# First step of an eight-core decoder trunk: groups in the order in which their inputs arrive, a tile in two column halves, and two more kinds of groups ahead of the gates

## The edit

It acts on the first chunk of the first half alone (f = 0, c = 0).

- Ahead of the first activations TensorE runs 44 matmuls of 512 columns on a zeroed tile, into bank 7.
- The second tile's activations are loaded in two halves of 256 columns; the weights of cc and ch are issued ahead of the first half, those of gc between the halves. The gates' weights (wab) are issued behind the weights of cb and of the next xr.
- TensorE does xr, cc and ch of tile 0, then the first column halves of the three for tile 1, gc of tile 0, its first half of tile 1, the four second halves, and then cb and the next chunk's xr, both of which stood behind the gates before.
- ScalarE empties the next chunk's xr ahead of the gates' tanh (it did so behind the second exp), and VectorE empties cb right behind the second tile of ch.

```diff
--- before.py
+++ after.py
@@ -19,6 +19,7 @@
 EPS = 1e-5
 NPAR = 21
 NF = 2 * DEPTH
+NWARM = 44
 NSLOT = 8
 NXV = 5
 PW = 1024
@@ -116,15 +117,22 @@
     out = []
     for f in range(NF):
         n = NT[f % 2]
-        out += [("xr", f, 0, t) for t in range(n)]
+        if f:
+            out += [("xr", f, 0, t) for t in range(n)]
         for c in range(NCH):
-            out += [("cc", f, c, t) for t in range(n)]
-            out += [(k, f, c, t) for k in ("ch", "gc") for t in range(n)]
+            if f or c:
+                out += [("cc", f, c, t) for t in range(n)]
+                out += [(k, f, c, t) for k in ("ch", "gc") for t in range(n)]
+            else:
+                out += [(k, 0, 0, t) for t in range(n) for k in ("xr", "cc", "ch")]
+                out += [(k, 0, 0, t) for k in ("gc", "cb") for t in range(n)]
+                out += [("xr", 0, 1, t) for t in range(n)]
             out += [(k, f, c, t) for t in range(n) for k in ("ga", "gx")]
             if projected(f, c):
                 out.append(("o", f - 1, c, 0))
-            out += [("cb", f, c, t) for t in range(n)]
-            if c < NCH - 1:
+            if f or c:
+                out += [("cb", f, c, t) for t in range(n)]
+            if (f or c) and c < NCH - 1:
                 out += [("xr", f, c + 1, t) for t in range(n)]
             out += [("gr", f, c, t) for t in range(n)]
         for j in range(NCH):
@@ -187,7 +195,7 @@
 
     "g_zero", "g_xh", "g_uh", "g_xr", "g_u",
 
-    "d_par", "d_tail", "d_wab", "d_tr0", "d_tr1", "d_wo", "d_st", "d_so", "d_gb",
+    "d_par", "d_x1b", "d_tail", "d_wab", "d_tr0", "d_tr1", "d_wo", "d_st", "d_so", "d_gb",
 ] + ["d_w%d" % i for i in range(NSLOT)] + ["d_x%d" % i for i in range(5)] + [
     "d_ld%d" % i for i in range(NXV)] + ["d_sv%d" % i for i in range(NXV)]
 
@@ -293,6 +301,37 @@
                                    src[:, k, o + col:o + col + N], start=(k == 0), stop=(k == NCH - 1))
                 ins.then_inc(S["p_" + kind], 1)
 
+            def part(kind, z):
+
+                s = weights(kind, 0, 0)
+                bk = bank(kind, 0, 0, 1)
+                for k in range(NCH):
+                    ins = e.matmul(ps[:, bk, z * 256:z * 256 + 256], wring[:, s, k * 128:(k + 1) * 128],
+                                   xb[:, k, 512 + z * 256:768 + z * 256], start=(k == 0), stop=(k == NCH - 1))
+                if z:
+                    ins.then_inc(S["p_" + kind], 1)
+
+            def first_step():
+
+                e.wait_ge(S["v_const"], 2)
+                for _ in range(NWARM):
+                    e.matmul(ps[:, 7, :], junk[:, 0:128], junk[:, 0:512], start=True, stop=True)
+                e.wait_ge(S["d_x0"], 16)
+                for kind in ("xr", "cc", "ch"):
+                    proj(kind, 0, 0, 0, xb)
+                e.wait_ge(S["d_x1"], 16)
+                for kind in ("xr", "cc", "ch"):
+                    part(kind, 0)
+                proj("gc", 0, 0, 0, xb)
+                part("gc", 0)
+                e.wait_ge(S["d_x1b"], 16)
+                for kind in ("xr", "cc", "ch", "gc"):
+                    part(kind, 1)
+                for t in range(2):
+                    proj("cb", 0, 0, t, xb)
+                for t in range(2):
+                    proj("xr", 0, 1, t, xb)
+
             def merge(f, j, t):
                 proj("g1", f, j, t, xb)
                 proj("g2", f, j, t, xb)
@@ -334,17 +373,21 @@
                 if f >= 2:
                     for z in range(2):
                         e.wait_ge(S["d_tr%d" % z], 16 * ((blk(f - 2, NB[h] - 1) + 1 - z) // 2))
-                for t in range(n):
-                    if l == 0:
-                        e.wait_ge(S["d_x%d" % (2 * h + t)], 16)
-                    proj("xr", f, 0, t, xb)
+                if f == 0:
+                    first_step()
+                else:
+                    for t in range(n):
+                        if l == 0:
+                            e.wait_ge(S["d_x%d" % (2 + t)], 16)
+                        proj("xr", f, 0, t, xb)
                 for c in range(NCH):
-                    for t in range(n):
-                        proj("cc", f, c, t, xb)
-                    for t in range(n):
-                        proj("ch", f, c, t, xb)
-                    for t in range(n):
-                        proj("gc", f, c, t, xb)
+                    if f or c:
+                        for t in range(n):
+                            proj("cc", f, c, t, xb)
+                        for t in range(n):
+                            proj("ch", f, c, t, xb)
+                        for t in range(n):
+                            proj("gc", f, c, t, xb)
                     if c == 0:
                         e.wait_ge(S["d_wab"], 16 * (l + 1))
                     e.wait_ge(S["v_xcb"], row(f, c))
@@ -353,9 +396,10 @@
                         gate("gx", 1, f, c, t)
                     if projected(f, c):
                         out_block(f - 1, c)
-                    for t in range(n):
-                        proj("cb", f, c, t, xb)
-                    if c < NCH - 1:
+                    if f or c:
+                        for t in range(n):
+                            proj("cb", f, c, t, xb)
+                    if (f or c) and c < NCH - 1:
                         for t in range(n):
                             proj("xr", f, c + 1, t, xb)
                     for t in range(n):
@@ -470,6 +514,8 @@
                         e.wait_ge(S["p_gc"], seq(f, c, t))
                         e.activation(out=SGC[:, col:col + N], in_=ps[:, BANK["gc", f, c, t][0], 0:N], func=AF.Silu,
                                      bias=par(l, 5, c)).then_inc(S["a_gc"], 1)
+                    if f == 0 and c == 0:
+                        take_xr(0, 1)
                     if f or c:
                         e.wait_ge(S["v_p"], row(f, c) - 1)
                     for t, (col, np_, ns) in enumerate(TL[h]):
@@ -551,6 +597,7 @@
             vo = Order(S["v_order"])
             hdone = {}
             e.memset(epst[:], 4.0 * EPS).then_inc(S["v_const"], 1)
+            e.memset(junk[:], 0.0).then_inc(S["v_const"], 1)
             e.wait_ge(S["d_par"], 16)
 
             def u_tile(f, c, t):
@@ -572,6 +619,17 @@
                                            in1=per(CC[:, col + np_:col + np_ + ns], 8), op0=ALU.add, op1=ALU.mult)
                 e.scalar_tensor_tensor(out=U[:, 2 + col:2 + col + np_], in0=ps[:, bk, 0:np_], scalar=par(l, 4, c),
                                        in1=CC[:, col:col + np_], op0=ALU.add, op1=ALU.mult).then_inc(S["v_u"], 1)
+
+            def branch(f, c):
+
+                l, h = divmod(f, 2)
+                for t, (col, np_, ns) in enumerate(TL[h]):
+                    N = np_ + ns
+                    e.wait_ge(S["p_cb"], seq(f, c, t))
+                    e.wait_ge(S["a_gc"], seq(f, c, t))
+                    e.scalar_tensor_tensor(out=SGC[:, col:col + N], in0=ps[:, BANK["cb", f, c, t][0], 0:N],
+                                           scalar=par(l, 2, c), in1=SGC[:, col:col + N], op0=ALU.add,
+                                           op1=ALU.mult).then_inc(S["v_cb"], 1)
 
             def residual(f, b):
 
@@ -686,6 +744,8 @@
                         e.tensor_copy(out=XCB[:, 0:w4], in_=XC[:, 0:w4]).then_inc(S["v_xcb"], 1)
                         for t in range(1, NT[h]):
                             u_tile(f, c, t)
+                        if f == 0 and c == 0:
+                            branch(f, c)
                     if chain:
                         e.wait_ge(S["a_sg"], end(f, p))
                         e.tensor_tensor(out=pb[:, p, 0:W], in0=T1[:, 0:W], in1=SG[:, 0:W],
@@ -712,13 +772,8 @@
                                            op0=ALU.mult, op1=ALU.add).then_inc(S["v_c3"], 1)
                     if projected(f, c):
                         residual(f - 1, c)
-                    for t, (col, np_, ns) in enumerate(TL[h]):
-                        N = np_ + ns
-                        e.wait_ge(S["p_cb"], seq(f, c, t))
-                        e.wait_ge(S["a_gc"], seq(f, c, t))
-                        e.scalar_tensor_tensor(out=SGC[:, col:col + N], in0=ps[:, BANK["cb", f, c, t][0], 0:N],
-                                               scalar=par(l, 2, c), in1=SGC[:, col:col + N], op0=ALU.add,
-                                               op1=ALU.mult).then_inc(S["v_cb"], 1)
+                    if f or c:
+                        branch(f, c)
                     e.wait_ge(S["a_tx"], end(f, c))
                     if h == 1:
                         t2s = per(T2[:, PW:W], 8)
@@ -832,11 +887,15 @@
 
             load(0)
             load_x(0)
-            load_x(1)
-            for n in range(1, 4):
-                load(n)
+            load(1)
+            load(2)
+            e.dma_start(out=xb[:, :, 512:768], in_=xT[:, :, 512:768]).then_inc(S["d_x1"], 16)
+            load(3)
```

(5 more changed lines are left out.)

## What the kernel has to compute

```python
z = x @ w_in + b_in
xr, gr, cb, cc, ch, gc, g_rnn, g_conv = jnp.split(z, SPLITS, axis=-1)
xr_c = causal_conv4(xr) + conv4_b
ga, gx = blockdiag(xr_c, w_a) + b_a, blockdiag(xr_c, w_x) + b_x   # 8 blocks of 128
a = exp(-C_RG * sigmoid(ga) * softplus(-lam))
b = sqrt(1 - a * a) * sigmoid(gx) * xr_c
hs = scan(h = a * h + b)
y_rnn = (hs * silu(gr)) @ w_rnn_out
y_conv = (cb * causal_conv3(cc * ch) * silu(gc)) @ w_conv_out
m = sigmoid(g_rnn) * y_rnn + sigmoid(g_conv) * y_conv
x = layernorm(ALPHA * x + m @ w_out)
```

## Where the time went without the edit

| | before |
|---|---|
| median time | 2688.66 us (lowest 2688.64) |
| profiled execution: its own time, span of its slowest core | 2688.48 us, 2686.9 us |
| TensorE matmul busy | 2643.2 us, 98% of the span |
| VectorE / ScalarE / GpSimd busy | 67% / 52% / 18% |
| chain that ended last | PE 98%, DMA 1%, issue 1% |
| TensorE's waits for the activations' DMA | 19.4 us in 2 waits |

### Its profile

How to read it: one execution, slowest core, us unless ns; L and a number is a source line. 1 busy time by engine, 2 the same in 40 slices (tenths; PEclk the granted TensorE clock), 3 DMA queues, 4 the chain that set the end, 5 groups by cost and what they waited for, 6 DMA issues and landing times.

```text
span 2686.9 us, 45152 instructions; the slowest of 8 cores (2685.1 to 2686.9 us)
## 1 busy us (share of the span) xinstructions
PE 2643.2 (98%) x14119; PEld 1393.5 (52%) x14272; DVE 1803.9 (67%) x2364; ACT 1397.5 (52%) x2028; POOL 482.4 (18%) x885
## 2 busy tenths in 40 slices
PE   7999999999999999999999999999999999999998
PEld 3444555565444455556544445555654444555564
DVE  4883489833888359883488726887358863689736
ACT  4771367722766246762367624766236651566423
POOL 2221122111111122111121112121112111222110
PEclk9999999999999999999999999999999999999999
DMA  8966656654667766675467685657456677545543
GB/s 116 152 86 87 90 95 109 109 98 69 108 117 127 122 87 101 109 124 86 68 99 125 127 125 80 111 97 138 65 73 118 105 140 117 91 87 99 101 71 110
DMA packets 178228, 278.13 MB, mean 104 GB/s; under 512 B 67152, under 2 KB 72272, under 8 KB 177488
## 3 DMA queue, kind: packets, MB, share of 16 engines
q0 software_dynamic: 102544, 182.76, 49.2%
q1 hardware_dynamic: 75456, 92.47, 13.4%
HBM read 407.19 MB, written 37.32 MB: 165 GB/s over the span
## 4 chain that ended last, share of the span: by engine, by line
PE 98%; DMA 1%; issue 1%; DVE 0%; ACT 0%; POOL 0%; DVEq 0%; ACTq 0%; POOLq 0%
PE ps L292 87%; PE ps L326 8%; PE ps L305 2%; DMA xb<-xT 1%; PE ps L307 0%; DVE XV L582 0%; ACT junk L445 0%; DVE XV L608 0%; DVE XV L797 0%; ACT T L478 0%; DVE XV L595 0%; POOL xb L831 0%; DVE XV L810 0%; POOL wring L824 0%; DVEq L966 0%
## 5 line engine op out<-in xcount | busy, mean ns | idle before, releaser
L292 PE MATMUL ps<-xb,wring 128*128 128x384 bf16 (+1 forms) x10150 | 1914.4, 347 | 24.1 <-DMA xb<-xT 19.4
L292 PEld LDWEIGHTS ps<-xb,wring 128*128 128x128 bf16 x10240 | 1002.5, 98 | 906.4 <-issue 24.4
L824 POOL DMA_DIRECT2D wring<-wall x640 | 352.1, 552 | 1654.8 <-PE ps L292 1616.5
L742 DVE SCALAR_TENSOR_TENSOR XC<-XC,ps 128x384 f32<-128x384 f32 (+1 forms) x160 | 97.2, 608 | 433.4 <-PE ps L292 426.2
L514 ACT ACTIVATE XC<-ps,der 128x384 f32<-128x384 f32 (+1 forms) x160 | 98.8, 625 | 524.1 <-PE ps L292 263.1
L471 ACT ACTIVATE SGC<-ps,parT 128x384 f32<-128x384 f32 (+1 forms) x160 | 99.7, 624 | 352.2 <-PE ps L292 352.2
L622 DVE SCALAR_TENSOR_TENSOR XC<-XR,parT,XC 128x1024 f32<-128x1024 bf16 (+1 forms) x192 | 263.4, 1372 | 5.1 <-issue 0.3
L292 PE MATMUL ps<-pb,wring 128*128 128x384 bf16 (+1 forms) x1271 | 259.0, 347 | 0.5
L292 PE MATMUL ps<-qb,wring 128*128 128x384 bf16 (+1 forms) x1272 | 259.0, 347 | 0.4
L326 PE MATMUL ps<-wo,mb 128*128 128x512 bf16 x1027 | 233.3, 379 | 6.3 <-issue 2.2
L751 DVE SCALAR_TENSOR_TENSOR V<-V,ps 128x384 f32<-128x384 f32 (+1 forms) x160 | 97.2, 608 | 133.6 <-PE ps L292 133.6
(11 more groups left out here) (79 smaller groups left out, 2280.7 us busy)
## 6 DMA issues: line engine op xcount, KB each, us to landing
wring<-wall POOLq DMA_DIRECT2D x640, 256.0 KB, 5.3
xscr<-XV SPq DMA_DIRECT2D x51, 512.0 KB, 5.6
XV<-xscr SPq DMA_DIRECT2D x51, 512.0 KB, 6.2
XV<-xin SPq DMA_DIRECT2D x17, 512.0 KB, 6.9
wo<-wo_d POOLq DMA_DIRECT2D x32, 256.0 KB, 7.0
y<-XV SPq DMA_DIRECT2D x16, 512.0 KB, 3.8
GB<-gb_d SPq DMA_DIRECT2D x4, 1024.0 KB, 13.1
xb<-xT POOLq DMA_DIRECT2D x3, 768.0 KB, 10.4
```

The costliest lines, as they stand in the source:

```text
L292: ins = e.matmul(ps[:, bk, 0:N], wring[:, s, k * 128:(k + 1) * 128], src[:, k, o + col:o + col + N], start=(k == 0), stop=(k == NCH - 1))
L742: e.scalar_tensor_tensor(out=XC[:, col:col + N], in0=XC[:, col:col + N], scalar=1.0, in1=ps[:, BANK["yr", f, j, t][0], 0:N], op0=ALU.add, ...
L824: e.dma_start(out=wring[:, n % NSLOT, :], in_=wall[n // NU // 2, n % NU]).then_inc(S["d_w%d" % (n % NSLOT)], 16)
```

## Expected

TensorE was taken to bound the kernel. Chunk 0's gates at 39.2 us, 0.7 of eviction and a 17.7 us loop put chunk 1's gates at 57.6 against 58.5: gain 0.9, so 2687.8 us, range 2685.0 to 2691.0.

## Timing with the edit

The kernel now needs 1.2% more time.

The changed kernel takes 2718.5 us against 2688.7 us; the ratio is 1.0118, with a 95% interval of 1.0106 to 1.0131. The profiled execution took 2727.94 us and its longest span is 2726.4 us. The chain that ended last is still TensorE for 98%.

A forecast was written before the change was run, and what follows sets the result against it.

The forecast's parts named there:

- the holes of the start turn into a wait for XCB: TensorE's early holes become a wait for XCB of chunk 1, with only 64 matmuls (14 us) to do between.
- a loop of 17.7 us: First tanh of chunk 0 to cast XCB of chunk 1: 19.2 us before, less two xr evictions (about 1.5 us).
- the second half of tile 1 lands near 28.5 us: Start loads: three 262 KB weights ahead of it add 4.6 us; with smaller packets it lands about 28.5 us.
- chunk 0's gates begin at 39.2 us: Behind the second half stand four half groups (3.8 us), cb and xr (6.9 us): gates at 39.2 us, against 36.9.
- the 27.6 us that the forecast had from the bytes alone: Landing of tile 1's second half, with three weights ahead of it at 171 GB/s, before allowing for smaller packets.
- 6 us a half: Slower case: small packets make each half cost 6 us, not 3.9; chunk 1's gates at 61.0 us, time 2691.2 us.
- 0.9: Gain in us at chunk 1's gates: 57.6 us against 58.5.
- near 3 us: Faster case: the gain if the start's loads flow as fast as the bytes allow.
- what the first chunk gains passes to the end one for one: TensorE hardly idles after its first activations, so gains reach the end, as far as chunk 1's gates come earlier.
- 0.216 us a matmul: TensorE's pace from one set of gates to the next: 21.6 us for 96 matmuls and the gates.

## Review

### Why the prediction was wrong: the order of events was right, the price of the hole was left out

**The main cause.** The change makes TensorE wait 4.1 us for the gates of chunk 1, that is for the convolved xr (XCB), which VectorE writes. Behind the wait TensorE works at half clock (1.2 GHz) for some 3.4 us, and when the full clock (2.4 GHz) returns, near 60 us, three late weight loads, which GpSimd issues behind VectorE's work, are under way at 96 to 205 GB/s (60 to 64 us, five cores). Most cores (20 of 32 in four executions) are then cut to 0.81 of the clock, most of them for some 160 us, which costs the slowest core 30 us: 2718.5 us against 2688.7. Filling the wait with 18 matmuls took the whole excess away (2687.5 to 2687.8 us, no core cut). Leaving the wait and issuing only the three loads earlier did nearly the same (2689.5 to 2690.6 us, no core cut). So in this kernel the cut needs both, the wait and the late loads.

**The forecast that the holes of the start turn into a wait for XCB.** Right, and well sized. The forecast was a loop of 17.7 us from the first tanh of chunk 0 to the cast XCB of chunk 1; it measured 17.8 (37.94 to 55.76 us). The wait was there, on the forecast instruction, with 4.1 us.

**The forecast that the second half of tile 1 lands near 28.5 us, so that chunk 0's gates begin at 39.2 us.** Too pessimistic: the half landed near 26.1 us (20.5 us behind its issue at 5.56), earlier even than the 27.6 us that the forecast had from the bytes alone. TensorE reaches the second halves near 26.7 us and does not wait, and the gates begin at 37.1 us. The forecast's strongest way to a slower time, 6 us a half, did not come about. At chunk 1's gates the gain was 2.2 us on core 7 (56.09 us, against 58.27 before) and not 0.9. The forecast's "near 3 us" for loads as fast as the bytes allow does not follow from its own sum: with 27.6 us the gates come at 38.3 and 56.7 us, a gain of 1.8.

**The forecast that what the first chunk gains passes to the end one for one, as far as the gates of chunk 1 come earlier.** This step failed. It took 0.216 us a matmul for granted behind the wait, and so put the wait at nothing beyond its length. On a core that was not cut, the gates of chunk 1 come 2.56 us and those of chunk 2 only 0.87 us earlier: half clock took 1.7 us. On a core that was cut, 70 us hold 268 matmuls and not 326, some 30 us over the 160. The trace of before had the first of these prices: the first eight matmuls ran at 0.45 us each, and the next ones, behind the 4.17 us in which TensorE waited for the second tile, at much the same pace (core 6, 11 matmuls in 4 us and then 20):

```profile
23.00:27.00 4.00, 4.00 (x11) 1.37 (x12) 0.00 (x0) 0.35 (x1) 0.00 (x0) 1.00 1.10 182
27.00:31.00 4.00, 4.00 (x20) 1.85 (x19) 3.25 (x3) 1.72 (x3) 0.19 (x1) 1.00 1.03 167
```

The clock column misses this here: it gives 1.00 on core 6, while core 7 of the same execution has 0.50 from 24 to 26 us. The forecast saw the cost where the change removed it, and not where the change put a new wait. The second price, the cut, no row of before showed.

**What the cut is not.** It does not come from the matmuls on zeros: without them the kernel took 2718.7 and 2719.7 us, and alone in the kernel before they changed nothing (2688.4 to 2690.4 us). A hole by itself, its place or the new order did not bring it: a wait of 4 us put on TensorE alone, in the old order at chunk 1 or at chunk 2 or in the new one at chunk 2, gave 2694 to 2696 us and no cut (two of these three ran on a chip where no kernel with frequent cuts was run). It does come when VectorE is held back in the kernel before, so that TensorE's hole and the late loads fall together: 2723.9 to 2725.9 us, 12 of 24 cores.

**What stays open.** The wait and the loads are not the whole condition. In the kernel before, TensorE came back from its wait for the second tile in the same way, near 27 us on core 6, with loads at 167 GB/s and VectorE at 3.25 of 4 us (the second row above), and no core was cut. What TensorE had done ahead of the wait (eight matmuls there, some 30 us of them here) and ScalarE's work at the return (1.7 of 4 us there, 3.9 here) are different, and neither was tried apart. VectorE's work at the return does not tell the runs apart: 3.2 of 4 us with the cut, 3.3 without it once the loads were early. Why some pairs of cores are spared in one execution and not in the next, and why cores 4 and 5 of the profiled execution were cut as early as 17.5 us, no run tells. Nor is the change shown to be worth anything without the cut: with the wait filled it took 2687.5 to 2687.8 us, against 2688.1 to 2689.1 of the kernel before beside it (ratio 0.9997, 0.9983 to 1.0011), and with the wait left and the loads early 2689.5 to 2690.6, against 2688.3 to 2689.8.

### What to carry to other kernels

Moving work ahead of a wait does not shorten the chain behind the wait: count what is left to do there, and if a hole opens, price it with the half clock behind it, from a place in the old trace where the engine came back from one. Look at the granted clock of all cores and all stretches before any other line when a kernel on all eight cores becomes slower without a longer chain. Where a hole of TensorE remains, try to fill it, even with matmuls on zeros, and to issue ahead the transfers that hang on the same late engine: either took the cut away here.

### What the runs showed of the hardware

The clock has a third level here besides half and full: 0.81, granted to a pair of cores together, for some 160 us on the cores cut behind the hole and for 233 us on the two cut at 17.5 us. Behind the hole it begins 4 to 6 us after the return of the full clock and ends while TensorE works on without a pause (core 7: from about 64.5 to 226 us). Dense matmuls on eight cores at full clock seldom lead to it by themselves: in 42 of the 44 executions of the kernel before that went with the experiments all cores kept a mean clock of 0.997 or more over some 2,686 us, and in two a pair was cut. The Trainium skill, in "TensorE: Matmul & The Clock Gate", Part 1, tells of a peak-current limit that takes a whole die to 13/16 of the clock when three of its cores run dense matmuls, holds it while the load lasts, and leaves zeroed operands alone. The level agrees (13/16 is 0.8125, and 0.81 was granted); the rest does not in the executions compared, since there pairs of cores were cut, for a bounded time, and the same load before and after it was not. That a current is behind it no run here can show.

Behind 4.06 us without a matmul core 0 was at 0.50 (58 to 60 us), and matmuls on zeros, which carry nothing, kept the clock at 1.00 through the same wait (52 to 70 us).
